# Modulated RMS norm on VectorE and ScalarE, with 1/rms kept in SBUF

## The chip, the cores and the metric

The kernel runs on one core of a Trainium2 chip. The metric is the device time of one execution in microseconds, and lower is better. Three runs of the kernel before gave 1551.14, 1551.16 and 1553.72 us; the median is 1551.16.

## What is computed

It is one inference step of a two-layer backbone on 128 context tokens and 256 latent tokens, with a model width of 1024. Each layer normalises and modulates its input twice:

```python
def rmsnorm(x, g):
    xf = x.astype(F32)
    y = xf * lax.rsqrt(jnp.mean(xf * xf, axis=-1, keepdims=True) + EPS)
    return (y * g.astype(F32)).astype(x.dtype)
...
h = rmsnorm(x, lw['norm1_g']) * (1.0 + sc1) + sh1
proj = h @ lw['w_in']
...
h2 = rmsnorm(x, lw['norm2_g']) * (1.0 + sc2) + sh2
a, b = jnp.split(h2 @ lw['w_ffn_in'], 2, axis=-1)
```

The scales `sc` and shifts `sh` come from a product of a conditioning vector with `w_mod` and differ between the context and the latent tokens. `proj` feeds three token mixers (gated linear attention, a convolution, differential attention), whose outputs are gated, projected and added to `x`; the second product feeds a gated feed-forward block, which is added too. Everything is float32.

## The kernel before

All activations lie transposed: the 128 partitions hold a slice of the width, and a tile is 128 partitions by 384 columns, columns 0 to 127 for the context tokens (`TP`) and 128 to 383 for the latent tokens. `x`, `h_hi` and `h_lo` are eight such tiles (`KD` = 8).

Each large product is made of three in a reduced format. A value is split into a high half, its rounded copy (type fp32r), and a low half, the value less the high one. TensorE adds up high x high, high x low and low x high (`mix`, L683 to L685). Weights come in pieces of 128 x 1024 (512 KB). SyncE sends for piece s into `w_raw` (two buffers, L472 to L474) when the high and the low half of piece s - 2 are made. ScalarE makes `w_hi` (`high`, L1137, in the feed-forward block L1403), GpSimd makes `w_lo` (`low`, L580), four buffers each, and TensorE gives a buffer back when it has used the piece.

The modulated norm stands ahead of two products in each layer. ScalarE squares the tiles, TensorE sums the squares over the partitions with a matrix of ones (L641), and ScalarE turns the sum into 1/rms by Ln (L1142, into `rstd` in SBUF) and Exp (L1144, into a bank of PSUM). For each tile k:

- VectorE, `times_rstd` (L1483): `xr` = `x` times 1/rms, read from PSUM, 384 columns in one TENSOR_TENSOR.
- VectorE, `modulate` (L1487): `xr` = `xr` times `eff` plus `mod`, one TENSOR_SCALAR for the context columns and one for the latent ones, in place. `eff` is gain times (1 + scale) and `mod` the shift, one value a partition.
- ScalarE, `h_high` (L1150): `h_hi` is the rounded copy of `xr`.
- GpSimd, `h_low` (L588): `h_lo` = `xr` - `h_hi`.
- TensorE waits for each tile's `h_lo` in the first product that reads it, then runs six matmuls on it.

The helper `done` makes VectorE wait for the end of the instruction that it has just issued, where the next one reads its result.

The norm runs four times. In the first norm of layer 0 the modulation vectors arrive late, so the code runs `times_rstd` for all eight tiles ahead of them, and `modulate` for all eight when `eff` is there. The other three run `modulated_norm`: `times_rstd` and `modulate` tile after tile.

The orders of the queues are written out by hand. In the first norm of a layer ScalarE's order is the high halves of pieces 0 and 1, `h_hi` of tiles 0 to 3, the high half of piece 2, `h_hi` of tiles 4 to 7, the high half of piece 3. GpSimd's order is the low halves of pieces 0 and 1, `h_lo` 0 to 5, the low half of piece 2, `h_lo` 6 and 7, the low half of piece 3. In the second norm the four weight pieces that the buffers hold are split before it, and `h_hi` 0 to 7 and `h_lo` 0 to 7 run with no weight piece in between. TensorE's order behind pieces 0 and 1 goes on with one product after the other; in layer 0 it has 8 column products with the `w_mod` loads (L626) between the pieces, and behind piece 5 a product (L958) whose result ScalarE waits for.

`xr` shares its memory with `gla_hi` and its neighbours, and `t` is a scratch tile with room for two.

Of the kernel before, what the change touches and what calls it, by code (L numbers as in the profile page):

```python
# [160 lines left out]
def memory(nc):  # L161
# [38 lines left out]
    own("conv_acc", [P, CT, AW])  # L200
    over("xr", [P, KD, T], gla)
    over("fac0", [P, 2, 2, NT, P], gla)
# [54 lines left out]
def program(nc, x_prompt, x_sample, cache_diff_k, cache_diff_v, state_gla, c, c_ctx, w_mod, b_mod, norm1_g, norm2_g,  # L257
# [3 lines left out]
    with ExitStack() as ctx:  # L261
# [46 lines left out]
        rstd_a = signal("rstd_a", 4)  # L308
        scaled = signal("scaled", 2 * KD)
        t_ready = signal("t_ready", 4 * KD)  # L310
        h_hi_ready = signal("h_hi_ready", 2 * KD)
        h_lo_ready = signal("h_lo_ready", 2 * KD)

# [260 lines left out]
        @block.gpsimd  # L574
        def _(pool):
            pool.sem_inc(lo_ready.sem, RAW)
            def low(n):
                pool.wait_ge(raw_full[n % RAW].sem, 16 * (n // RAW + 1))
                pool.wait_ge(hi_ready.sem, n + 1 + RAW)
                nc.gpsimd.tensor_tensor(m["w_lo"][:, n % SPL], m["w_raw"][:, n % RAW], m["w_hi"][:, n % SPL].bitcast(F32),  # L580
                                        ALU.subtract).then_inc(lo_ready.sem, 1)

            def h_low(l, which):
                for k in range(KD):
                    if which == 0 and k == 6:
                        low(l * PIECES + RAW)
                    pool.wait_ge(*h_hi_ready.at(l, KD * which + k + 1))
                    nc.gpsimd.tensor_tensor(m["h_lo"][:, k, :], m["xr"][:, k, :], m["h_hi"][:, k, :].bitcast(F32),  # L588
                                            ALU.subtract).then_inc(h_lo_ready.sem, 1)

            for l in range(DEPTH):
                for s in range(PIECES):
                    if s == RAW:
                        h_low(l, 0)
                    if s == FI0 + SPL:
                        h_low(l, 1)
                    if s != RAW:
                        low(l * PIECES + s)


        @block.tensor
        def _(pe):
# [74 lines left out]
            for l in range(DEPTH):  # L677
# [25 lines left out]
                def chunk_piece(s):  # L703
# [26 lines left out]
                    else:  # L730
                        for j in range(4):
                            k = 4 * half + j
                            if c == 0:
                                pe.wait_ge(*h_lo_ready.at(l, k + 1))
                            ins = mix(s, [j * 256, j * 256 + P], [out[:, 0, :], out[:, 1, :]], k, h, k == 0, k == KD - 1)
# [314 lines left out]
                for i in range(PAIRS):  # L1050
                    for half_chunk in range(4):
# [8 lines left out]
                        for j in range(4):  # L1060
                            k = 4 * half + j
                            if part_b == 0:
                                pe.wait_ge(*h_lo_ready.at(l, KD + k + 1))
                            ins = mix(s, [j * 256, j * 256 + P], [pair[part_b][:, 0, :], pair[part_b][:, 1, :]], k, h,
                                      k == 0, k == KD - 1)
# [47 lines left out]
        def _(act):  # L1113
# [18 lines left out]
            for l in range(DEPTH):  # L1132
# [6 lines left out]
                def inverse_rms(which):  # L1139
# [3 lines left out]
                    act.wait_ge(*rstd_a.at(l, 2 * which + 1))  # L1143
                    fn(ps[:, 4 * which + 2, 0:T], m["rstd"][:], ACT.Exp, scale=-0.5).then_inc(rstd_a.sem, 1)  # L1144

                def h_high(which, tiles):

                    for k in tiles:
                        act.wait_ge(*t_ready.at(l, 2 * (KD * which + k + 1)))
                        fn(m["h_hi"][:, k, :], m["xr"][:, k, :], ACT.Copy).then_inc(h_hi_ready.sem, 1)  # L1150

                def evacuate(c):
# [8 lines left out]
                    elif c == K_LR:  # L1161
                        act.wait_ge(*h_lo_ready.at(l, KD))
                        fn(m["lrT"][:], src[0:2 * RANK, 0, :], ACT.Copy).then_inc(done, 1)
# [262 lines left out]
        def _(dve):  # L1426
# [39 lines left out]
            for l in range(DEPTH):  # L1466
# [14 lines left out]

                def times_rstd(which, k):
                    done(v.tensor_tensor(m["xr"][:, k, :], m["x"][:, k, :], ps[:, 4 * which + 2, 0:T], ALU.mult), scaled)  # L1483

                def modulate(which, k):
                    for j, cols in SEGS:
                        v.tensor_scalar(m["xr"][:, k, cols], m["xr"][:, k, cols], m["eff"][:, which, k, j:j + 1],  # L1487
                                        m["mod"][:, 24 * which + k, j:j + 1], ALU.mult, ALU.add).then_inc(t_ready.sem, 1)

                def modulated_norm(which):  # L1490
                    dve.wait_ge(*rstd_a.at(l, 2 * which + 2))
                    for k in range(KD):
                        times_rstd(which, k)
                        modulate(which, k)

# [37 lines left out]
                if l == 0:  # L1533
                    dve.wait_ge(*rstd_a.at(l, 2))
                    for k in range(KD):
                        times_rstd(0, k)
                    mod_take(0, 1)
                    mod_put(0, 1)
                dve.wait_ge(mod_out.sem, vec_at[l, 1] + 1)
                mod_final(0, 16)  # L1540
                mod_gain(0)
                if l == 0:
                    for k in range(KD):
                        modulate(0, k)
                else:
                    modulated_norm(0)
                for a, b in ((0, PAD), (PAD + TP, Y_S), (Y_S + TS, YW)):
# [330 lines left out]
```

## Time and profile before

| | |
|---|---|
| median of 3 runs | 1551.16 us |
| profiled execution, its own time | 1552.03 us |
| its span, first to last instruction | 1550.2 us |
| TensorE matmul, share of the span | 94% |
| VectorE | 50% |
| ScalarE | 38% |
| GpSimd | 48% |
| mean granted TensorE clock | 0.982 of full |

The engines are PE (TensorE's matmuls), PEld (its weight loads), DVE (VectorE), ACT (ScalarE), POOL (GpSimd) and SP (SyncE, whose queue issues the loads). All times are in us unless marked ns, counted from the start of the span. A row of the timeline or of the waits names what released an engine behind the arrow.

### The profile page before, as it was taken

The page shows a single profiled execution, that of the slowest core. Times are in us where ns is not written, and L with a number is a line of the kernel's source. Part 1 is how long each engine was busy: PE and PEld are TensorE (multiplying, and loading weights), DVE is VectorE, ACT ScalarE, POOL GpSimd, SP SyncE. Part 2 cuts the span into 40 slices and gives each one's busy share as a digit, 9 for nine tenths or more (in the row PEclk, how much of TensorE's full clock was granted, in tenths as well). Part 3 has the DMA queues.
Part 4 walks back from the last instruction along what each step waited for, and adds up shares of the span by engine and source line. Part 5 has one row for each costly group of instructions (what it writes and reads, how often), then busy time and mean ns, then how long its engine had stood idle before and what let it go on. Part 6 is the DMA issues. An engine that isn't in the chain of part 4 may idle for free.

```text
span 1550.2 us, 22488 instructions
## 1 busy us (share of the span) xinstructions
PE 1460.9 (94%) x9117; PEld 1357.5 (88%) x9117; DVE 768.6 (50%) x978; ACT 594.6 (38%) x779; POOL 747.5 (48%) x324
## 2 busy tenths in 40 slices
PE   5889899999998999999988998999999989999997
PEld 2778898898997999999978888898989979999996
DVE  3369975994674111120054799489747341221002
ACT  2363344444633332332224533444445333333221
POOL 0645343443465555555545444334435655555551
PEclk9899999999999999999999999999999999999999
DMA  8746232332443454563315633243326333343331
GB/s 324 247 136 214 74 107 76 109 96 88 152 165 100 163 177 164 182 210 123 125 45 190 216 123 92 72 116 96 96 71 214 124 96 123 124 134 124 123 123 55
DMA packets 161264, 208.67 MB, mean 135 GB/s; under 512 B 9228, under 2 KB 135176, under 8 KB 161160
## 3 DMA queue, kind: packets, MB, share of 16 engines
q1 hardware_dynamic: 161160, 207.22, 41.7%
q8 instruction: 73, 1.20, 0.3%
q14 instruction: 31, 0.25, 0.0%
HBM read 204.05 MB, written 3.15 MB: 134 GB/s over the span
## 4 chain that ended last, share of the span: by engine, by line
PE 72%; DVE 14%; ACT 6%; DMA 3%; issue 2%; POOL 1%; SPq 1%; DVEq 0%; ACTq 0%; POOLq 0%
PE ps L683 20%; PE ps L685 19%; PE ps L684 19%; DVE conv_acc L1513 2%; PE ps L626 2%; DVE xr L1487 2%; ACT w_hi L1137 1%; PE ps L641 1%; DMA w_raw<-in_w_in_dram 1%; DVE gates L1781 1%; DMA mod_late<-in_w_mod_dram 1%; PE ps L727 1%; PE ps L728 1%; PE ps L729 1%; ACT gates L1377 1%
## 5 line engine op out<-in xcount | busy, mean ns | idle before, releaser
L580 POOL TENSOR_TENSOR w_lo<-w_raw,w_hi 128x1024 fp32r<-128x1024 f32 x288 | 714.0, 2481 | 738.5 <-ACT w_hi L1137 574.6
L683 PE MATMUL ps<-h_hi,w_hi 128*128 128x384 f32 x1600 | 555.2, 347 | 24.8 <-POOL h_lo L588 20.7
L685 PE MATMUL ps<-h_hi,w_lo 128*128 128x384 f32 x1600 | 540.3, 338 | 0.0
L684 PE MATMUL ps<-h_lo,w_hi 128*128 128x384 f32 x1600 | 540.2, 338 | 0.0
L1137 ACT ACTIVATE w_hi<-w_raw 128x1024 fp32r<-128x1024 f32 x200 | 211.2, 1057 | 461.6 <-PE ps L685 292.8
L683 PEld LDWEIGHTS ps<-h_hi,w_hi 128*128 128x128 f32 x1600 | 304.1, 190 | 50.3 <-issue 28.9
L684 PEld LDWEIGHTS ps<-h_lo,w_hi 128*128 128x128 f32 x1600 | 304.5, 190 | 1.7
L685 PEld LDWEIGHTS ps<-h_hi,w_lo 128*128 128x128 f32 x1600 | 304.2, 190 | 0.0
L1513 DVE SCALAR_TENSOR_TENSOR conv_acc<-conv_in,cw,conv_acc 128x399 f32<-128x399 f32 x240 | 189.6, 851 | 1.7
L1403 ACT ACTIVATE w_hi<-w_raw 128x1024 fp32r<-128x1024 f32 x88 | 93.3, 1060 | 244.6 <-PE ps L685 233.6
L1803 DVE TENSOR_TENSOR sq<-sq,ps 128x768 f32<-128x768 f32 x22 | 21.0, 954 | 273.6 <-PE ps L685 273.6
L683 PE MATMUL ps<-act_hi,w_hi 128*128 128x384 f32 x352 | 120.2, 342 | 2.3 <-issue 2.3
L1498 DVE SCALAR_TENSOR_TENSOR x<-ps,mod,x 128x128 f32<-128x128 f32 x32 | 11.2, 351 | 215.8 <-PE ps L685 215.8
L685 PE MATMUL ps<-act_hi,w_lo 128*128 128x384 f32 x352 | 117.7, 334 | 0.0
L684 PE MATMUL ps<-act_lo,w_hi 128*128 128x384 f32 x352 | 117.7, 334 | 0.0
L683 PEld LDWEIGHTS ps<-act_hi,w_hi 128*128 128x128 f32 x352 | 66.1, 188 | 4.0 <-issue 2.9
L684 PEld LDWEIGHTS ps<-act_lo,w_hi 128*128 128x128 f32 x352 | 66.1, 188 | 1.1
L685 PEld LDWEIGHTS ps<-act_hi,w_lo 128*128 128x128 f32 x352 | 66.1, 188 | 0.0
L1805 DVE TENSOR_TENSOR act_lo<-sq,act_hi 128x768 fp32r<-128x768 f32 x22 | 55.4, 2520 | 20.1 <-ACT act_hi L1410 20.1
L727 PE MATMUL ps<-w_hi,h_hi 128*128 128x256 f32 x192 | 57.0, 297 | 0.0
L729 PE MATMUL ps<-w_hi,h_lo 128*128 128x256 f32 x192 | 54.3, 283 | 0.0
L728 PE MATMUL ps<-w_lo,h_hi 128*128 128x256 f32 x192 | 54.3, 283 | 0.0
(239 smaller groups left out, 1737.4 us busy)
## 6 DMA issues: line engine op xcount, KB each, us to landing
w_raw<-in_w_in_dram SPq DMA_DIRECT2D x112, 512.0 KB, 3.6
w_raw<-in_w_ffn_in_dram SPq DMA_DIRECT2D x88, 512.0 KB, 3.5
mod_late<-in_w_mod_dram SPq DMA_DIRECT2D x64, 512.0 KB, 5.5
w_raw<-in_w_ffn_out_dram SPq DMA_DIRECT2D x44, 512.0 KB, 3.7
mod_early<-in_w_mod_dram SPq DMA_DIRECT2D x32, 512.0 KB, 4.7
w_raw<-in_w_branch_dram SPq DMA_DIRECT2D x24, 512.0 KB, 3.4
w_raw<-in_w_out_dram SPq DMA_DIRECT2D x16, 512.0 KB, 3.3
out_dram<-stage SPq DMA_DIRECT2D x6, 256.0 KB, 2.3
```

What stands on the lines that cost most here:

```text
L580: nc.gpsimd.tensor_tensor(m["w_lo"][:, n % SPL], m["w_raw"][:, n % RAW], m["w_hi"][:, n % SPL].bitcast(F32), ALU.subtract).then_inc(lo_rea ...
L626: ins = mm(ps[32 * j:32 * j + 32, bank, 0:QW], m["cond"][:, k, :], w[:, QW * j:QW * j + QW], start=k == 0, stop=k == KD - 1)
L683: mm(out, hi[:, at:at + P], rhs[0][:, k, :], start=start, stop=False)
L684: mm(out, hi[:, at:at + P], rhs[1][:, k, :], start=False, stop=False)
L685: ins = mm(out, lo[:, at:at + P], rhs[0][:, k, :], start=False, stop=stop)
L727: mm(o, x[0], w[0], start=k == 0 and tt != 1, stop=False, skip_group_check=True)
L728: mm(o, x[0], w[1], start=False, stop=False, skip_group_check=True)
L729: ins = mm(o, x[1], w[0], start=False, stop=k == KD - 1, skip_group_check=True)
L1137: fn(m["w_hi"][:, s % SPL, :], m["w_raw"][:, s % RAW, :], ACT.Copy).then_inc(hi_ready.sem, 1)
L1403: fn(m["w_hi"][:, s % SPL, :], m["w_raw"][:, s % RAW, :], ACT.Copy).then_inc(hi_ready.sem, 1)
L1513: v.scalar_tensor_tensor(acc, src, wt, acc, ALU.mult, ALU.add).then_inc(tap.sem, 1)
L1805: v.tensor_tensor(m["act_lo"][:, 2 * i:2 * i + 2, :], m["sq"][:], m["act_hi"][:, 2 * i:2 * i + 2, :].bitcast(F32), ALU.subtract).then_inc( ...
```

## The change

The product with 1/rms and the gain are done in one VectorE instruction a segment, from `x` and an `rstd` in SBUF, into the scratch `t`. ScalarE adds the shift while it makes the high half, and VectorE, not GpSimd, makes the low half, adding the shift again from `t`. GpSimd is left with the weights' low halves alone, in plain order. `t` has two buffers, so `norm_t` of tile k waits for the `h_lo` of tile k - 2. In layer 0 nothing of the norm is left ahead of the modulation vectors. The semaphores for `h_hi` and `h_lo` count two a tile.

```diff
-    over("xr", [P, KD, T], gla)
...
-            def h_low(l, which):
-                for k in range(KD):
-                    if which == 0 and k == 6:
-                        low(l * PIECES + RAW)
-                    pool.wait_ge(*h_hi_ready.at(l, KD * which + k + 1))
-                    nc.gpsimd.tensor_tensor(m["h_lo"][:, k, :], m["xr"][:, k, :], m["h_hi"][:, k, :].bitcast(F32),
-                                            ALU.subtract).then_inc(h_lo_ready.sem, 1)
-
-            for l in range(DEPTH):
-                for s in range(PIECES):
-                    if s == RAW:
-                        h_low(l, 0)
-                    if s == FI0 + SPL:
-                        h_low(l, 1)
-                    if s != RAW:
-                        low(l * PIECES + s)
+            for n in range(DEPTH * PIECES):
+                low(n)
...
-                                pe.wait_ge(*h_lo_ready.at(l, k + 1))
+                                pe.wait_ge(*h_lo_ready.at(l, 2 * (k + 1)))
...
-                    fn(ps[:, 4 * which + 2, 0:T], m["rstd"][:], ACT.Exp, scale=-0.5).then_inc(rstd_a.sem, 1)
+                    fn(m["rstd"][:], m["rstd"][:], ACT.Exp, scale=-0.5).then_inc(rstd_a.sem, 1)
...
                         act.wait_ge(*t_ready.at(l, 2 * (KD * which + k + 1)))
-                        fn(m["h_hi"][:, k, :], m["xr"][:, k, :], ACT.Copy).then_inc(h_hi_ready.sem, 1)
+                        for j, cols in enumerate((slice(0, TP), slice(TP, T))):
+                            fn(m["h_hi"][:, k, cols], m["t"][:, k % 2, cols], ACT.Identity,
+                               bias=m["mod"][:, 24 * which + k, j:j + 1]).then_inc(h_hi_ready.sem, 1)
...
-                def times_rstd(which, k):
-                    done(v.tensor_tensor(m["xr"][:, k, :], m["x"][:, k, :], ps[:, 4 * which + 2, 0:T], ALU.mult), scaled)
-
-                def modulate(which, k):
+                def norm_t(which, k):
+                    if k >= 2:
+                        dve.wait_ge(*h_lo_ready.at(l, 2 * (KD * which + k - 1)))
                     for j, cols in SEGS:
-                        v.tensor_scalar(m["xr"][:, k, cols], m["xr"][:, k, cols], m["eff"][:, which, k, j:j + 1],
-                                        m["mod"][:, 24 * which + k, j:j + 1], ALU.mult, ALU.add).then_inc(t_ready.sem, 1)
+                        done(v.scalar_tensor_tensor(m["t"][:, k % 2, cols], m["x"][:, k, cols], m["eff"][:, which, k, j:j + 1],
+                                                    m["rstd"][:, cols], ALU.mult, ALU.mult), t_ready)
+
+                def norm_low(which, k):
+                    dve.wait_ge(*h_hi_ready.at(l, 2 * (KD * which + k + 1)))
+                    for j, cols in SEGS:
+                        v.scalar_tensor_tensor(m["h_lo"][:, k, cols], m["t"][:, k % 2, cols],
+                                               m["mod"][:, 24 * which + k, j:j + 1],
+                                               m["h_hi"][:, k, cols].bitcast(F32), ALU.add, ALU.subtract
+                                               ).then_inc(h_lo_ready.sem, 1)
 
                 def modulated_norm(which):
                     dve.wait_ge(*rstd_a.at(l, 2 * which + 2))
-                    for k in range(KD):
-                        times_rstd(which, k)
-                        modulate(which, k)
+                    norm_t(which, 0)
+                    norm_t(which, 1)
+                    norm_low(which, 0)
+                    for k in range(2, KD):
+                        norm_t(which, k)
+                        norm_low(which, k - 1)
+                    norm_low(which, KD - 1)
...
                 if l == 0:
-                    dve.wait_ge(*rstd_a.at(l, 2))
-                    for k in range(KD):
-                        times_rstd(0, k)
                     mod_take(0, 1)
                     mod_put(0, 1)
...
-                if l == 0:
-                    for k in range(KD):
-                        modulate(0, k)
-                else:
-                    modulated_norm(0)
+                modulated_norm(0)
```

## Rows read from the trace of the kernel before

**Rows 1.** The page, busy time of each engine.
```profile
PE 1460.9 (94%) x9117; PEld 1357.5 (88%) x9117; DVE 768.6 (50%) x978; ACT 594.6 (38%) x779; POOL 747.5 (48%) x324
```

**Rows 2.** View of waits, all: who waited for whom, us in total, times, longest.
```profile
PE ps L683 <- POOL h_lo L588: 20.7, 20, 7.4
```

**Rows 3.** Timeline of N2: start, length, instruction, idle time before and its releaser.
```profile
488.76 0.55 DVE L1483 TENSOR_TENSOR xr<-x,ps 128x384 f32<-128x384 f32 x1 [3.44 <-ACT ps L1144]
489.35 0.67 DVE L1487 TENSOR_SCALAR xr<-xr,eff,mod 128x128 f32<-128x128 f32 x2
...
490.51 1.34 DVE L1487 TENSOR_SCALAR xr<-xr,eff,mod 128x128 f32<-128x128 f32 x2
490.65 1.06 POOL L588 TENSOR_TENSOR h_lo<-xr,h_hi 128x384 fp32r<-128x384 f32 x1 [2.67 <-ACT h_hi L1150]
...
492.49 1.07 POOL L588 TENSOR_TENSOR h_lo<-xr,h_hi 128x384 fp32r<-128x384 f32 x1 [0.79 <-ACT h_hi L1150]
...
503.63 1.00 POOL L588 TENSOR_TENSOR h_lo<-xr,h_hi 128x384 fp32r<-128x384 f32 x1 [0.79 <-ACT h_hi L1150]
...
504.68 0.44 PE L683 MATMUL ps<-h_hi,w_hi 128*128 128x384 f32 x1 [0.45 <-POOL h_lo L588]
```

**Rows 4.** N1: timeline, then busy time, granted clock and loads of two stretches.
```profile
40.98 10.99 DVE L1487 TENSOR_SCALAR xr<-xr,eff,mod 128x128 f32<-128x128 f32 x16
...
53.78 2.39 POOL L580 TENSOR_TENSOR w_lo<-w_raw,w_hi 128x1024 fp32r<-128x1024 f32 x1
...
55.03 0.33 PE L684 MATMUL ps<-h_lo,w_hi 128*128 128x384 f32 x1
...
55.20 0.34 PE L685 MATMUL ps<-h_hi,w_lo 128*128 128x384 f32 x1
...
43.00:49.00 6.00, 5.53 (x17) 5.56 (x18) 6.00 (x10) 3.27 (x6) 4.93 (x6) 0.50 0.22 83
...
56.00:79.00 23.00, 23.00 (x146) 19.33 (x143) 0.00 (x0) 10.38 (x15) 9.68 (x5) 0.93 0.95 334
```

**Rows 5.** Groups by line and shape: count, busy us, mean ns, idle before, releaser.
```profile
L1500 DVE SCALAR_TENSOR_TENSOR x<-ps,mod,x 128x256 f32<-128x256 f32 x32 | 15.5, 484 | 1.1
L1498 DVE SCALAR_TENSOR_TENSOR x<-ps,mod,x 128x128 f32<-128x128 f32 x32 | 11.2, 351 | 215.8 <-PE ps L685 215.8
L1816 DVE SCALAR_TENSOR_TENSOR x<-x,prm,rstd 128x384 f32<-128x384 f32 x8 | 4.3, 614 | 3.2 <-ACT rstd L1422 3.2
...
L1150 ACT ACTIVATE h_hi<-xr 128x384 fp32r<-128x384 f32 x32 | 16.7, 524 | 42.6 <-DVE xr L1487 42.6
L1371 ACT ACTIVATE conv_s<-conv_z,prm 128x384 f32<-128x384 f32 x8 | 4.3, 606 | 0.0
L1144 ACT ACTIVATE ps<-rstd 128x384 f32<-128x384 f32 x4 | 2.0, 495 | 0.1
```

**Rows 6.** VectorE: timeline of a waiting pair; all of L1487, ns min/median/max.
```profile
482.36 0.35 DVE L1498 SCALAR_TENSOR_TENSOR x<-ps,mod,x 128x128 f32<-128x128 f32 x1 [6.66 <-PE ps L685]
482.74 0.48 DVE L1500 SCALAR_TENSOR_TENSOR x<-ps,mod,x 128x256 f32<-128x256 f32 x1
...
L1487 DVE TENSOR_SCALAR xr<-xr,eff,mod x64: 335/406/2489, 41.0 to 1258.8; 128x128 f32<-128x128 f32 x32, 128x256 f32<-128x256 f32 x32
```

**Rows 7.** Timeline: two SBUF inputs on VectorE beside a weight split on GpSimd.
```profile
400.17 2.40 POOL L580 TENSOR_TENSOR w_lo<-w_raw,w_hi 128x1024 fp32r<-128x1024 f32 x1 [4.07 <-ACT w_hi L1137]
...
401.16 1.83 DVE L1736 SCALAR_TENSOR_TENSOR gg<-gg,subg,rstd 128x384 f32<-128x384 f32 x1 [3.86 <-ACT rstd L1218]
```

**Rows 8.** N3: timeline of SyncE's queue and of ScalarE, and one stretch.
```profile
809.62 0.37 SPq L474 DMA_DIRECT2D w_raw<-in_w_in_dram  x1
...
814.75 0.37 SPq L474 DMA_DIRECT2D w_raw<-in_w_in_dram  x1
...
828.88 1.06 ACT L1137 ACTIVATE w_hi<-w_raw 128x1024 fp32r<-128x1024 f32 x1 [2.31 <-DMA w_raw<-in_w_in_dram]
...
800.00:804.00 4.00, 4.00 (x14) 3.49 (x14) 3.93 (x7) 2.27 (x4) 2.15 (x2) 0.57 0.00 0
```

More of the change, by code:

```diff
@@ L308, in program @@
         rstd_a = signal("rstd_a", 4)
-        scaled = signal("scaled", 2 * KD)
         t_ready = signal("t_ready", 4 * KD)
-        h_hi_ready = signal("h_hi_ready", 2 * KD)
-        h_lo_ready = signal("h_lo_ready", 2 * KD)
+        h_hi_ready = signal("h_hi_ready", 4 * KD)
+        h_lo_ready = signal("h_lo_ready", 4 * KD)
         pair_read = [signal(f"pair_read{i}", PAIR_OF.count(i)) for i in range(2)]
@@ L1062, in _ @@
                             if part_b == 0:
-                                pe.wait_ge(*h_lo_ready.at(l, KD + k + 1))
+                                pe.wait_ge(*h_lo_ready.at(l, 2 * (KD + k + 1)))
                             ins = mix(s, [j * 256, j * 256 + P], [pair[part_b][:, 0, :], pair[part_b][:, 1, :]], k, h,
@@ L1161, in evacuate @@
                     elif c == K_LR:
-                        act.wait_ge(*h_lo_ready.at(l, KD))
+                        act.wait_ge(*h_lo_ready.at(l, 2 * KD))
                         fn(m["lrT"][:], src[0:2 * RANK, 0, :], ACT.Copy).then_inc(done, 1)
```

## The prediction

> **What bounds the kernel now.** I read the page first. TensorE is busy for 94% of the span [rows 1], so a shorter norm pays only where TensorE stands idle for it. The view of waits says where: TensorE's queue waited 20 times, 20.7 us in all, for `h_lo`, the low half of the normalised activations, which GpSimd writes at L588 [rows 2]. The norm runs four times (two a layer), over eight tiles each. I call them N1 (from 40.98 us), N2 (488.76), N3 (794.93) and N4 (the second of layer 1, instruction for instruction like N2), and read their timelines.
>
> In N2 VectorE multiplies a tile by 1/rms from PSUM (0.55 us), then modulates it in two TENSOR_SCALARs. The first pair takes 0.67 us. The next takes 1.34, because GpSimd's `h_lo` of the tile before runs from 490.65 for 1.06 and VectorE's second instruction ends only with it [rows 3]. So the tiles come 1.84 to 1.86 us apart (490.65, 492.49, and 503.63 for the eighth), in a ring of ScalarE, GpSimd and the held VectorE. The last `h_lo` ends at 504.63 and TensorE starts on it at 504.68. TensorE needs about 1.05 us a tile (six matmuls, 0.17 apart in [rows 4]), so it is starved through N2, N3 and N4. N1 is another case. Its products with 1/rms were made before the gains were there, and after 40.98 only the modulation is left, 10.99 us for 16 instructions [rows 4]. TensorE is then at half clock, with 0.33 us a matmul and about 1.9 a tile (17 matmuls in 5.53 us at a granted clock of 0.50), and starts the last matmul of pieces 0 and 1 at 55.20. Behind it TensorE is busy 23.00 of 23.00 us [rows 4]: no slack takes up a delay.
>
> **The change, part by part.** GpSimd loses 32 `h_lo` instructions. VectorE gets per tile T(k), two SCALAR_TENSOR_TENSORs (128 and 256 columns) from `x` and `rstd`, each waited for, and L(k), two more that write `h_lo`, with no wait between them. The order is T0 T1 L0 T2 L1 ... T7 L6 L7. ScalarE writes `h_hi` in two instructions with a bias.
>
> *VectorE.* 128 columns cost 0.351 us and 256 cost 0.484 with one input in PSUM; from SBUF alone 384 columns take 0.614, on the same line [rows 5]. A waited-for instruction follows 0.03 to 0.04 behind the end of the one before (482.36 + 0.35, then 482.74 [rows 6]); two with no wait overlap (the pair at 489.35 took 0.67, where its members take 0.335 and 0.406 singly, so 0.07 to 0.08 [rows 3, 6]). T is then 0.39 + 0.52 = 0.91, L is 0.27 + 0.52 = 0.79, and a tile is 1.70 us against 1.86. The ends of this term are 1.59 (the gap behind L overlapped too; the code waits behind each of T's) and 1.82 (no overlap).
>
> *ScalarE.* 384 columns cost 0.524 as a copy and 0.606 with a bias [rows 5]. Taking VectorE's 1 ns a column as a bound from above, and the overlap of 0.08, the pair costs 0.6 to 0.9; I take 0.8. It lies beside L(k-1) and T(k+1), 1.70 us of other work, and costs nothing there; without that cover it would cost its 0.8 a tile. At the end L7 waits 0.06 longer than L6 lasts. The exponential (0.495 [rows 5]) now writes SBUF; by the copy's 0.524 I add 0.03, with 0 and 0.1 as ends.
>
> *N2 and N4.* T0 starts at 488.79. T0, T1 and L0 make 2.61, six tiles 10.20, the wait 0.06, L7 0.75: 13.62 us. The last `h_lo` is there at 502.41, not 504.63: **2.2 us gained** in each. TensorE works on at once. No `w_lo` of GpSimd falls inside, because ScalarE's next `w_hi` stands behind all eight `h_hi` in its queue.
>
> *The port.* In N1 and N3 one does. ScalarE's copy of piece 2 stands behind `h_hi` 3, and GpSimd's `w_lo` of it, 2.4 us, no longer stands behind six `h_lo`. It meets VectorE in the middle of L3. A SCALAR_TENSOR_TENSOR of two SBUF inputs met such a `w_lo` at 401.16: 1.83 us instead of 0.61, ended 0.42 after it [rows 5, 7]. I take 2.3 us once in either norm; 0, and 4.8 if piece 3's `w_lo` meets it too, are the ends.
>
> *N3.* T7 ends at 794.96 + 1.82 + 10.20 + 2.3 = 809.3. Then come `h_hi` 7 (0.8), the `w_hi` of piece 3 (1.05), handovers (0.1) and its `w_lo` (2.4): 813.65, and SyncE sends for piece 5. It did so at 814.75, and these loads set the pace until ScalarE at 828.88 is through waiting for one [rows 8]. **1.05 us gained.** Piece 4's load goes out at 804.7, not 809.62 [rows 8], but what it feeds waits for ScalarE's and GpSimd's order behind piece 3.
>
> *N1.* The products with 1/rms, hidden before, now lie on the path. L7 ends at 40.98 + 13.62 + 2.3 = 56.9 and L6 at 56.05; TensorE, with two tiles to do from there, starts its last matmul at 58.0, not 55.20: **2.8 us lost**. Piece 3's `w_lo` slips from 53.78 [rows 4] to 57.3, and pieces 5 to 7 with it, but TensorE, itself late, still reaches each after it is ready. In N3 the granted clock fell in a starved stretch (0.57 of full from 800 to 804 [rows 8]). The same in N1 would make the last tiles some 0.3 us later; I add 0.2.
>
> The sum: -2.2 - 2.2 - 1.05 + 2.8 + 0.2 = **-2.45 us**. The profiled execution took 1552.03 us (span 1550.2), 0.87 above the median of the runs, 1551.16. I carry the difference over: 1548.7 us. About 0.2%, 3.1 us, is what a measurement of this kernel can tell from no change.
>
> **A rule weighed.** In the rows two VectorE instructions with no wait between overlap by 0.08 us, and behind a wait 0.03 to 0.04 lie between [rows 3, 6]. The Trainium skill (VectorE: DVE Perf Modes, "The DRAIN you can't avoid") has it that the pipe drains either way: eight chained copies took the same with a semaphore after each as with one at the end. By it L would cost what T costs, 0.91, and the sum would be about 0.4 us, not -2.45.
>
> **The rivals.** With p us a tile on VectorE each norm moves by 6 (p - 1.70), and all four by 24 times it.
>
> *No overlap*, p = 1.82: +2.9, the sum 0.4, 1551.6 us. For it: L's output is of another type (fp32r) than in the rows that I read. Against it: the pair in [rows 3]. Chance 0.12.
>
> *More gained.* Either piece 4's load, 4.9 us sooner, carries through N3, 3.85 more (1544.9), or N1's loss is taken up behind it, 2.8 more (1545.9). For the first: those loads are what ScalarE waits for [rows 8]. Against: by the code piece 5 waits for piece 3's halves. Against the second: 23.00 of 23.00 us [rows 4]. Were VectorE not held by `w_lo` at all, 4.6 us would be saved, but [rows 7] shows it held. Chance 0.20 together.
>
> *Slower.* VectorE now carries what GpSimd did, in one queue, with three handovers a tile: T waits for an older `h_lo`, L for T and for both halves of `h_hi`. If it stalls at them, p rises. The change breaks even at p = 1.80 and is 3.1 us slower from p = 1.93; at 2.0 the sum is +4.75, 1555.9 us. For it: the ring of before was one of handovers too. Against: each wait on ScalarE has 1.70 us of VectorE's own work in front. Chance 0.07.
>
> **How the numbers follow.** The forecast has 0.61. Its own spread, by p and the port, is -5.1 to +0.4 (1.59 to 1.82), most of it between -4 and -1, and some 0.3 of it lies beyond -3.1. Faster by over 0.2%: 0.61 x 0.3 + 0.20 = 0.38. Slower: 0.07. Within: 0.55. The range runs from 1545.6, which takes in the second way of more gained, to 1551.7, which takes in no overlap; the slower case and the largest gains stay out.
>
> **What would show it.** In the profile after: T and L 1.70 us a tile in N2, none of them held; `h_lo` 7 there 13.6 us after the first T starts (15.9 before); TensorE's waits for `h_lo` now on VectorE; one VectorE instruction of some 2.8 us in L3 of N1 and of N3; N1's last matmul of piece 1 at 58.0; in N3 piece 5's load 18.8 us after the first T (19.8 before). Wrong would be a pitch of 1.8 or more, a second held instruction, a TensorE that catches up behind N1, or stretches between the norms that change length.

## The result and the profile after

The change made the kernel faster: 1545.28 us, the median of six runs, against 1551.78 us for the kernel before in the same comparison. The ratio is 0.9957, 95% interval 0.9945 to 0.9970: 6.5 us, where 2.45 were forecast, and 0.3 us below the range. The profiled execution took 1545.8 us (span 1544.0), the one of before 1552.03 (span 1550.2).

First the changed kernel's page, busy time of each engine:

```profile
PE 1456.4 (94%) x9117; PEld 1354.0 (88%) x9117; DVE 764.5 (50%) x1010; ACT 603.5 (39%) x811; POOL 716.0 (46%) x292
```

GpSimd lost 32 us of work and VectorE did not become busier [rows 1]: four short instructions a tile replace one product and two modulations that were held. The view of waits of the changed kernel has, for [rows 2]:

```profile
PE ps L667 <- DVE h_lo L1478: 20.1, 21, 7.6
```

The releaser is now VectorE. The sum is almost the old 20.7: N1 waits longer (9.6 us against 7.4), the others less. Its groups by line and shape:

```profile
L1478 DVE SCALAR_TENSOR_TENSOR h_lo<-t,mod,h_hi 128x256 fp32r<-128x256 f32 x32 | 19.5, 610 | 0.0
L1135 ACT ACTIVATE h_hi<-t,mod 128x256 fp32r<-128x256 f32 x32 | 15.8, 493 | 0.0
L1472 DVE SCALAR_TENSOR_TENSOR t<-x,eff,rstd 128x256 f32<-128x256 f32 x32 | 15.5, 485 | 1.1
```

The mean of 610 ns contains two held instructions of some 2.6 us; the others take 480. The timeline of N2 in the changed kernel, which answers to [rows 3]:

```profile
492.32 1.78 DVE L1472 SCALAR_TENSOR_TENSOR t<-x,eff,rstd 128x128 f32<-128x128 f32 x4 [3.47 <-ACT rstd L1128]
494.14 0.75 DVE L1478 SCALAR_TENSOR_TENSOR h_lo<-t,mod,h_hi 128x128 fp32r<-128x128 f32 x2
494.92 0.87 DVE L1472 SCALAR_TENSOR_TENSOR t<-x,eff,rstd 128x128 f32<-128x128 f32 x2
495.83 0.75 DVE L1478 SCALAR_TENSOR_TENSOR h_lo<-t,mod,h_hi 128x128 fp32r<-128x128 f32 x2
...
504.29 1.58 DVE L1478 SCALAR_TENSOR_TENSOR h_lo<-t,mod,h_hi 128x128 fp32r<-128x128 f32 x4
```

A pair that writes `t` takes 0.87 us, each of its members waited for; a pair that writes `h_lo`, with no wait between, 0.75. The pitch is 495.83 - 494.14 = 1.69 us, and the last `h_lo` ends 13.55 us after the first `t` starts. Now N1 and N3 of the changed kernel, in its timeline:

```profile
46.98 2.85 DVE L1478 SCALAR_TENSOR_TENSOR h_lo<-t,mod,h_hi 128x128 fp32r<-128x128 f32 x2
47.18 2.37 POOL L578 TENSOR_TENSOR w_lo<-w_raw,w_hi 128x1024 fp32r<-128x1024 f32 x1 [6.89 <-ACT w_hi L1121]
...
57.30 0.34 PE L669 MATMUL ps<-h_hi,w_lo 128*128 128x384 f32 x1
...
796.41 1.78 DVE L1472 SCALAR_TENSOR_TENSOR t<-x,eff,rstd 128x128 f32<-128x128 f32 x4 [2.32 <-ACT rstd L1128]
...
803.30 2.83 DVE L1478 SCALAR_TENSOR_TENSOR h_lo<-t,mod,h_hi 128x128 fp32r<-128x128 f32 x2
...
814.84 0.37 SPq L472 DMA_DIRECT2D w_raw<-in_w_in_dram  x1
...
829.13 1.06 ACT L1121 ACTIVATE w_hi<-w_raw 128x1024 fp32r<-128x1024 f32 x1 [2.42 <-DMA w_raw<-in_w_in_dram]
```

In each, one pair is held to 2.8 us by a `w_lo` that starts inside it (at 47.18 and at 803.50).

**Where the rest went.** Both kernels run the same 9117 matmuls in the same order, so the time between two of them can be compared. Named by their time in the first profile of before, stretches in us (the first two kernels have further profiles from runs below):

| stretch | before, 3 profiles | changed, 2 profiles | mean difference |
|---|---|---|---|
| 0 to 40 | 40.4, 38.3, 38.2 | 39.7, 39.7 | +0.7 |
| 40 to 88 (N1) | 44.6, 44.6, 44.6 | 48.1, 47.8 | +3.3 |
| 88 to 200 | 112.1, 111.9, 111.8 | 110.5, 112.3 | -0.6 |
| 440 to 470 | 29.9, 30.6, 32.6 | 32.2, 30.9 | +0.5 |
| 486 to 506 (N2) | 19.8, 19.8, 19.8 | 17.7, 17.7 | -2.1 |
| 793 to 830 (N3) | 37.0, 36.8, 37.3 | 35.4, 35.4 | -1.6 |
| 1208 to 1230 | 22.0, 20.3, 23.1 | 18.4, 18.8 | -3.2 |
| 1247 to 1266 (N4) | 19.0, 19.0, 19.0 | 16.9, 16.9 | -2.1 |
| 1536 to the end | 14.2, 14.2, 14.2 | 13.3, 13.3 | -0.9 |

All others agree to 0.3 us. The four norms are worth -2.5, the forecast's -2.45, but in part by luck: N1 lost 0.3 more than was forecast and N3 gained 0.5 more. Two stretches without any changed code, the last one and that from 1208 to 1230 us, bring -4.1. The latter is the end of layer 1's merge of the three branches (N_BR loop), where TensorE waits for the last gate sum. Its row before, then in the changed kernel (the second profile of it has 0.63 us idle there):

```profile
1211.80 0.41 PE L683 MATMUL ps<-h_hi,w_hi 128*128 128x384 f32 x1 [2.23 <-DVE h_lo L1785]
```
```profile
1210.19 0.41 PE L667 MATMUL ps<-h_hi,w_hi 128*128 128x384 f32 x1 [0.25 <-DVE h_lo L1775]
```

### The profile page after: what moved, and what is told of

Read it like the earlier page. It is cut to its first block, busy times and chain, and to the rows that moved or that the text cites. A ratio compares the mean times of both kernels' runs of the same rounds, so it can differ in the third digit from the quotient of the medians.

```text
span 1544.0 us, 22548 instructions
## 1 busy us (share of the span) xinstructions
PE 1456.4 (94%) x9117; PEld 1354.0 (88%) x9117; DVE 764.5 (50%) x1010; ACT 603.5 (39%) x811; POOL 716.0 (46%) x292
## 4 chain that ended last, share of the span: by engine, by line
PE 72%; DVE 15%; ACT 6%; DMA 3%; issue 2%; POOL 1%; SPq 0%; DVEq 0%; ACTq 0%; POOLq 0%
PE ps L667 20%; PE ps L668 19%; PE ps L669 19%; DVE conv_acc L1510 2%; PE ps L610 2%; DVE t L1472 2%; PE ps L625 2%; ACT w_hi L1121 1%; DVE h_lo L1478 1%; DVE gates L1771 1%; DMA w_raw<-in_w_in_dram 1%; PE ps L711 1%; POOL w_lo L578 1%; PE ps L713 1%; PE ps L712 1%
## 5 line engine op out<-in xcount | busy, mean ns | idle before, releaser
L1495 DVE SCALAR_TENSOR_TENSOR x<-ps,mod,x 128x128 f32<-128x128 f32 x32 | 11.2, 351 | 215.7 <-PE ps L669 215.7
```

## Experiments

### Which norm brings what

The kernels below have the old code for some norms and the new for the others, by a table `NEW` of (layer, norm). The old `h_lo` and `h_hi` count two on their semaphores. Shown is a part of the edit of the kernel with N2 and N4 new:

```diff
+NEW = ((0, 1), (1, 1))
...
+                    if s == FI0 + SPL and (l, 1) not in NEW:
+                        h_low(l, 1)
...
+                    if (l, which) not in NEW:
+                        for k in range(KD):
+                            times_rstd(which, k)
+                            modulate(which, k)
+                        return
```

A null test came first, the kernel before against itself.

> The kernel before, unchanged, as a null test and for a second profile of it. Question: my four norms account for about -2.6 us between the two profiles, but the kernels differ by 6.5 us in the median (1551.8 against 1545.3). Theory A (the part that the norms do not explain belongs to the kernel before: the instruction streams between the norms meet at other moments, which sets who takes the port first and where the granted clock falls, and does so the same way in every execution): ratio 1.000 +- 0.001, median within 1.5 us of 1551.8, and a profile whose spells of low clock sit where they sat in the first one (32, 73, 83, 155, 800, 838, 910, 1213, 1251 us) to within a few us. Theory B (the spells fall at random from run to run): the ratio is still 1, but of the nine places fewer than half return, and spans of single executions scatter by 2 us or more.

Measured: ratio 0.9996 (0.9986 to 1.0007). Single executions of this kernel range from 1546 to 1558 us over all comparisons, so six runs settle a median to about 1 us and one profile's sum less well. A spell of low clock is a stretch of some us in which half the full clock was granted. Four of the nine came back (82, 153, 836 and 908 us), the ones at 1213 and 1251 are gone and the others moved. Neither theory is right as put: some spells return, some don't.

> Only the second norm of each layer (N2, N4) in the new form, N1 and N3 as before. By the terms of my prediction 2 x -2.2 = -4.4 us, 1547.4 us, ratio 0.9972. Theory A (the rest, about -3.6, comes from a shift in time of the stretches behind a norm): some other sum, since N1 no longer shifts what follows by +2.8; between -2 and -7. Rival C (the second norms gain more than 2.2 each than the profile of after shows, as TensorE keeps its clock): -6 or more, ratio 0.996 or less, with N2 and N4 of 3 us each.

Measured: 1545.16 us, ratio 0.9955 (0.9938 to 0.9971), -7 us. N2 and N4 are 2.1 us shorter each in its profile, so rival C is out: the excess is not in these two norms.

> Only the first norm of layer 0 (N1) in the new form, the other three as before. By the terms of my prediction +2.8 + 0.2 = +3.0 us, 1554.8 us, ratio 1.0019. My recorded rival that the loss is taken up behind N1: 1551.8, ratio 1.000, with the loss of about 2.8 us at 88 us gone by the end of the gated linear attention of layer 0 (the first profiles show 1.75 of it going at 155 us, where the kernel before has a spell of low clock). Theory A: between -1 and +3, with matmuls of layer 1 that stand at another distance from those of before than at 200 us, although nothing is changed there.

Measured: 1.0005 (0.9992 to 1.0018), +0.8 us, though the stretch from 40 to 58 us is 2.8 longer than in the kernel before. That is no sign that N1's loss was given back. In this kernel the old norms take longer than in the kernel before (N2 20.3 us for 19.8, N3 37.9 for 37.0, N4 19.5 for 19.0; the cause is open), the stretch from 1208 to 1230 us takes 19.7 for 21.8, and the last one 13.7 for 14.2.

> All norms but the first of layer 0 in the new form. By the terms of my prediction -4.4 - 1.05 = -5.45 us, 1546.35 us, ratio 0.9965, which is 1 us above the change as made, though the change carries N1's loss of 2.8 besides. If the loss of N1 is really borne in the change as made, and the rest is fixed, this one is 2.8 us faster than it: 1542.5 us, ratio 0.9940. If N1's loss is taken up behind it: the same as the change as made, 1545.3, ratio 0.9958.

Measured: 1544.06 us, 0.9946 (0.9927 to 0.9965). By the ratios that is 1.7 us below the changed kernel, but the two intervals overlap, so this run does not tell a cost of 1 us for N1 from one of 3. By the rows N1 (40 to 88) takes 44.2 us here and 47.8 to 48.1 in the changed kernel.

> Only N2 in the new form. By the row -2.1 us in N2 (19.8 to 17.7 us between the same two matmuls): 1549.6, ratio 0.9986. N2 and N4 together gave -6.9, not -4.2. Theory G (N2, by shifting layer 1, shortens its merge, where TensorE waits 1.8 to 2.4 us at 1209 us in the five profiles with N2 new and 2.7 to 3.8 in the five with N2 old): this kernel has 1.8 to 2.4 there, and -3.4 in all, 1548.3, ratio 0.9978. Chance or another cause: 2.7 to 3.8.

> Only N4 in the new form. Nothing ahead of N4 is changed, so by the rows -2.1 us, 1549.6, ratio 0.9986, and TensorE's wait at 1209 us as in the kernel before, 2.7 to 3.8 us. If it falls to 1.8 to 2.4 here too, it cannot be N2's shift in time; then the number of instructions of the engines or chance stays.

Measured: N2 alone 0.9966 (0.9954 to 0.9978), N4 alone 0.9970 (0.9957 to 0.9983), 5.3 and 4.7 us by the ratios, for a row of 2.1 each. From the matmul at 1208 us to that at 1211 us took 2.5 us with N2 alone and 1.9 with N4 alone, so theory G fell: N4 comes behind that place, and still it was shorter. The rows have the excess: from 1208 to 1230 us 19.2 and 18.5 instead of 21.8, at the end 13.7 instead of 14.2, against 0.5 to 0.8 more in the old norms.

### The price of a wait

> The changed kernel with VectorE made to wait for the end of each of its two h_lo instructions as it does for the two that write t. By the rows of my prediction (two with no wait between overlap by 0.08 us, behind a wait 0.04 lie between) a tile takes 1.82 instead of 1.70 us and the four norms 24 x 0.12 = 2.9 us more: 1548.2, ratio 0.9976. By the rule that the pipe drains either way: no more than 0.3 us, 1545.5, ratio 0.9958, and a pitch of 1.70 in N2.

```diff
                     for j, cols in SEGS:
-                        v.scalar_tensor_tensor(m["h_lo"][:, k, cols], ...).then_inc(h_lo_ready.sem, 1)
+                        done(v.scalar_tensor_tensor(m["h_lo"][:, k, cols], ...), h_lo_ready, 2 * (KD * which + k) + j + 1)
```

Measured: 1550.55 us, 0.9996 (0.9985 to 1.0007). The 64 waits cost 5 to 6 us, nearly the whole gain; by the rows 0.9 us in N1, 1.3 in N2, 2.4 in N3 and 1.3 in N4, 5.9 in all. Its timeline in N2:

```profile
495.77 0.87 DVE L1472 SCALAR_TENSOR_TENSOR t<-x,eff,rstd 128x128 f32<-128x128 f32 x2
496.68 0.87 DVE L1478 SCALAR_TENSOR_TENSOR h_lo<-t,mod,h_hi 128x128 fp32r<-128x128 f32 x2
497.65 0.87 DVE L1472 SCALAR_TENSOR_TENSOR t<-x,eff,rstd 128x128 f32<-128x128 f32 x2
```

The `h_lo` pair takes 0.87 instead of 0.75, and the next `t` comes 0.97 behind it, not 0.78: 1.88 us a tile, 0.19 more.

> The changed kernel with no wait behind the two instructions that write t either (the next reader of t is ordered by ScalarE's h_hi). The waits on h_lo cost 0.20 us a tile and 5.3 us in all when they were added. By the same price for T: the pair takes 0.75 instead of 0.87 us, a tile about 1.54 instead of 1.69, each of N2 and N4 1.1 us shorter, the four norms 3.6 to 4.8: 1541.1 us, ratio 0.9930. Rival F (ScalarE, 0.80 us for its pair plus two handovers, ends last once VectorE waits for nothing): pitch no better than 1.69, 1545.3, ratio 0.9958. In N1 TensorE at half clock needs 1.9 us a tile, so there the gain may be half.

```diff
-                        done(v.scalar_tensor_tensor(m["t"][:, k % 2, cols], ...), t_ready)
+                        v.scalar_tensor_tensor(m["t"][:, k % 2, cols], ...).then_inc(t_ready.sem, 1)
```

Measured: 1537.78 us, 0.9907 (0.9889 to 0.9925), nearly twice the gain that was expected. Its timeline in N2, then its view of waits:

```profile
490.69 0.75 DVE L1472 SCALAR_TENSOR_TENSOR t<-x,eff,rstd 128x128 f32<-128x128 f32 x2
491.35 0.74 DVE L1478 SCALAR_TENSOR_TENSOR h_lo<-t,mod,h_hi 128x128 fp32r<-128x128 f32 x2
492.13 0.75 DVE L1472 SCALAR_TENSOR_TENSOR t<-x,eff,rstd 128x128 f32<-128x128 f32 x2
```
```profile
PE ps L667 <- DVE h_lo L1478: 12.9, 8, 7.1
```

The pitch is 1.44 us: the pair shrinks by 0.12, and `h_lo` overlaps with the end of `t` (491.35 against 490.69 + 0.75 = 491.44). N2 and N4 take 16.0 and 15.2 us, 1.7 less each than in the change as made, N3 1.4 less, and N1 2.8 less, where about half a gain was expected: 7.6 in all. ScalarE, 0.80 us a tile, did not become the limit (rival F).

> N1 in the old form, the other three norms in the new form without the waits behind t. Three quarters of the gain of the run above on top of the run with N2 to N4 new (1544.06, ratio 0.9946): 1540.9, ratio 0.9927. If N1's old form is worth its 2.8 us of the forecast beside the run above: 1539, ratio 0.992; if N1 costs about 1 us, as the runs so far say, the two runs differ by no more than 1.

Measured: 1537.99 us, 0.9899 (0.9882 to 0.9915). With N1 old or new the two agree, in the rows too (N1 45.1 and 45.2 us): without the waits the new form of N1 costs nothing. Both beat the change as made by 7 us by the medians, 8 to 9 by the ratios.

### What the other stretches hang on

> The kernel before with eight satisfied waits more at the head of GpSimd's stream, nothing else. In every profile so far GpSimd starts one of its instructions about 0.29 us late at each 128th of its recorded instructions (numbers 68, 196, 324, 452, 580). In both profiles of the kernel before, number 452 is the weight split at 1171.97 us, in the merge of layer 1, which without the delay would start 35 ns ahead of VectorE's L1781 and with it comes behind. Theory D (this lost port race makes the merge longer, and the change removed it by having fewer GpSimd instructions): now number 452 falls four splits earlier, near 1157 us; the split at 1171 starts 0.11 us behind its semaphore, TensorE's wait at 1209 us falls from 2.6-2.7 us to 0.8-1.9 us, and the time by 1.0 to 3.5 us (the last with the spell of low clock at 1213): 1549.5, ratio 0.9987. Theory B (chance): ratio 1.000 +- 0.001 and a wait at 1209 us anywhere between 0.8 and 2.7.

> The changed kernel with 24 satisfied waits more at the head of GpSimd's stream, as many as it has h_lo fewer by the merge of layer 1. Theory D: number 452 is again the split at the first gate sum of that merge, it starts about 0.4 us behind its semaphore and behind VectorE, TensorE's wait at 1209 us rises from 0.76 us to 2.6 us, and the time from 1545.3 by about 1.9 us to 1547.2, ratio 0.9970. Theory B: 1545.3, ratio 0.9958, and a wait of no fixed size.

```diff
             pool.sem_inc(lo_ready.sem, RAW)
+            for _ in range(8):
+                pool.wait_ge(lo_ready.sem, 1)
```

Measured: 0.9997 (0.9984 to 1.0010) and 0.9955 (0.9940 to 0.9969). Two satisfied waits make one instruction, so the shifts were four and twelve. The first moved the late start off the split at 1171.97 us, and the 1208 to 1211 us took 2.7, against 3.6 to 4.9 in the kernel before; the second missed the split that it aimed at, and the stretch stayed at 2.0. No effect on the time can be told, and theory D in this form, one lost race, is not shown. In the first, the stretch from 1208 to 1230 us was 2.5 us shorter than before, but that from 830 to 1208 was 2.2 longer (380.0 us for 377.9, at about 940).

> The kernel before with five products of 0.55 us (written to a scratch that nobody reads) on VectorE ahead of the modulation of N1: N1 late by 5 x 0.59 = 2.9 us, as in the changed kernel, with no other form. GpSimd's stream is as before. My term for N1's loss: +2.9 us, 1554.7. Theory E (about 1.3 us of a delay of this size is given back at 150 to 200 us, where TensorE after an idle time of 3.1 us loses a spell of full clock in the kernel before and did not in the two kernels with N1 late): +1.6 us, 1553.3, and the stretch from 150 to 200 us takes 48.6 us, not 49.9. Theory D besides: TensorE's wait at 1209 us stays at 2.6 to 2.7 us, since the streams are the old ones, which tells that the 1.9 us of the run with N1 alone new came from GpSimd's instruction count and not from the delay.

Measured: 0.9994 (0.9982 to 1.0007). It delayed nothing. Its timeline, then that of the kernel before in its first profile, then in its second:

```profile
35.20 0.17 DVE L1531 SCALAR_TENSOR_TENSOR eff<-mod,prm 128x16 f32<-128x16 f32 x1
35.41 2.90 DVE L1545 TENSOR_TENSOR t<-x,ps 128x384 f32<-128x384 f32 x5
38.35 12.82 DVE L1488 TENSOR_SCALAR xr<-xr,eff,mod 128x128 f32<-128x128 f32 x16
```
```profile
36.29 2.37 DVE L1525 TENSOR_TENSOR mod<-mod_sum,prm 128x32 f32<-128x32 f32 x1
38.69 2.25 DVE L1530 SCALAR_TENSOR_TENSOR eff<-mod,prm 128x16 f32<-128x16 f32 x1
```
```profile
35.12 0.17 DVE L1530 SCALAR_TENSOR_TENSOR eff<-mod,prm 128x16 f32<-128x16 f32 x1
```

In the first profile of the kernel before, `mod` and `eff`, 0.2 us each when free, were held 2.3 us each by the weights' low halves, which ran from 36.27 for 4.64. In its other two profiles, and here, both ended before the low halves began (at 35.65, 35.71 and 35.77), and the first modulation was held instead. Here the five products ran in time in which the first modulation would else have been held. So which instruction is held is drawn anew in each execution, and theory E was not tested. This kernel served later: five more VectorE instructions, and its last stretch was 13.3 us, not 14.2, that from 1208 to 1230 us 19.4, not 21.8, and again that from 830 to 1208 us 2.2 longer.

Four repeats then asked what belongs to a program and what is drawn anew.

> The kernel before, unchanged, a third profile. If the length of the merge's last wait belongs to the program: 3.6 to 3.8 us again between the two matmuls at 1208 and 1211 us. If it is drawn anew: anywhere from 1.8 to 3.8. Ratio 1.000 +- 0.001; three variants that should equal the kernel before came out 0.0003 to 0.0006 below 1, so a small bias of that size would show again.

> Only N4 new, the same program as before. If the wait belongs to the program: 1.9 us again, and ratio 0.997 again, 4.7 us or so, of which 2.1 in N4. If it is drawn anew: 1.8 to 3.8, and the ratio's two measurements together decide whether N4 is worth more than its 2.1 us (ratio 0.9986).

> Only N1 new, the same program as before. Its rows say +2.8 us (ratio 1.0018), its first measurement 1.0005 (+0.8 us). If a part of the loss is given back between the norms by the program itself: 1.0005 again, and a profile with no spell of low clock between 150 and 200 us and 3.0 us at 1208 to 1211. If not: the mean of both near 1.0018.

> The changed kernel, unchanged, a second profile. If the wait belongs to the program: 1.8 us again at 1208 to 1211; ratio 0.9957 again. The stretch from 454 to 470 us, 2.3 us longer than in the kernel before in the first profile because of a spell of low clock at 459.6, tells whether the spells are drawn anew: without it that stretch is 16.6 to 17 us.

| kernel | ratio (interval) | 1208 to 1211, us | 1536 to the end, us |
|---|---|---|---|
| before, third profile | 0.9999 (0.9988 to 1.0010) | 3.8, 3.6, 4.9 | 14.2, 14.2, 14.2 |
| N4 new | 0.9967 (0.9955 to 0.9979) | 1.9, 2.8 | 13.7, 13.7 |
| N1 new | 1.0012 (1.0002 to 1.0022) | 3.0, 3.5 | 13.7, 13.7 |
| changed | 0.9960 (0.9947 to 0.9972) | 1.8, 2.2 | 13.3, 13.3 |

(All profiles of each kernel are listed, the ratio is the new one.) The merge's wait varies by up to 1.3 us between executions of one program and by more between programs; the last stretch is fixed by the program. The spells are partly drawn anew. One stretch of the first and then the second profile of the changed kernel: busy time of PE, PEld, DVE, ACT and POOL, then the granted clock (0.86 and 1.00), DMA share and GB/s:

```profile
453.00:465.00 12.00, 9.45 (x46) 9.16 (x46) 3.72 (x5) 4.24 (x5) 7.81 (x3) 0.86 0.40 131
```
```profile
453.00:465.00 12.00, 9.17 (x53) 8.88 (x52) 4.89 (x5) 3.80 (x4) 6.99 (x4) 1.00 0.43 138
```

What belongs to the program was then found in the DMA view, which lists **instruction loads** in queues of their own. This is the last part of the kernel before (the first lines are the DMA share and the rate in 40 slices of its last 9 us):

```profile
DMA  0000000001999999999999999999300000000000
GB/s 0 0 0 0 0 0 0 0 0 46 346 382 392 373 373 382 392 391 364 383 400 373 373 373 400 373 355 391 137 9 9 9 0 0 0 0 0 0 0 0
...
q14 instruction: 1, 0.01, 0.2%
```

One load of 8 KB lands on the output's last transfers, and the rate trails off at 9 GB/s. In all twenty profiles of this study the last stretch follows it: 14.2 us with a load 12.4 us into it (five), 13.7 with one at 3.4 to 3.6 us (five), 13.3 with none or one at 4.1 (ten). It goes with the number of VectorE's recorded instructions, waits included: 1216 in the kernel before and 1472 in the last run below, both 64 beyond a multiple of 128, have the load at 12.4 us; 1221 has it at 4.1, 1231 at 3.4 to 3.6, and counts of 1240 to 1304 have none. The last two runs add satisfied waits in idle time, which moves the loads, and leave the norms as they are.

> The kernel before with satisfied waits in idle time (104 instructions on GpSimd at its head, 15 on VectorE and 8 on ScalarE ahead of each norm), so that each engine's instruction count stands, modulo 128, where it stands in the changed kernel; the norms are the old ones. Theory I (the place of the instruction loads is worth the part that the norms do not explain): last stretch 13.3 us instead of 14.2, no 8 KB load at 1204 us, from the matmul at 1208 to that at 1211 us below 3.3 us (3.6 to 4.9 in the three profiles of the kernel before), and 2 to 3.5 us less in all: 1549, ratio 0.998. Theory B (chance and the norms): ratio 1.000, though the last stretch may still be 13.3.

> The mirror: the changed kernel with satisfied waits so that at layer 1's merge the counts of VectorE, ScalarE and GpSimd stand where they stand in the kernel before, and VectorE's again at the end. Theory I: last stretch 14.2 us instead of 13.3, an 8 KB load near 1204 us, from the matmul at 1208 to that at 1211 us above 2.7 us (1.8 and 2.2 in the changed kernel), and 2 to 3 us more in all: 1547.8, ratio 0.9975. Theory B: 1545.5, ratio 0.9958, but for the 0.9 us of the last stretch if the load comes back there.

```diff
                 def modulated_norm(which):
+                    for _ in range(30):
+                        dve.wait_ge(start_v.sem, 1)
                     dve.wait_ge(*rstd_a.at(l, 2 * which + 2))
```

That is one of the places in the kernel before. It has 30 such waits ahead of the first norm too, 16 on ScalarE in each norm and 208 at GpSimd's head. The changed kernel has 48 at GpSimd's head, 208 on ScalarE at the start of layer 0, and on VectorE 166 near the start and 226 ahead of the last sums of layer 1.

| | before | before, loads moved | changed | changed, loads moved |
|---|---|---|---|---|
| ratio | 1 | 0.9983 | 0.9957, 0.9960 | 0.9983 |
| interval | | 0.9969 to 0.9996 | 0.9945 to 0.9970, 0.9947 to 0.9972 | 0.9969 to 0.9998 |
| 8 KB loads from 1160 to 1210 us (first profile of each, in the time of before's) | 1174.6, 1180.5, 1204.6 | 1164.8, 1180.8 | 1164.5, 1180.6 | 1174.7, 1181.3, 1205.1 |
| 1208 to 1230 us | 22.0, 20.3, 23.1 | 19.1 | 18.4, 18.8 | 22.6 |
| 1536 to the end | 14.2 | 13.35 | 13.3 | 14.2 |

With loads moved the old norms gained 2.6 us (0.6 to 4.8), and with loads put back the new norms lost 3.4 us by the medians (1545.3 to 1548.7), 3.6 to 4.0 by the ratios. Both stretches changed sides. Read the other way: with the loads about where the kernel before has them, the new norms are worth 2.6 us (0.3 to 4.8), which is the 2.45 of the forecast, and the places of the loads another 2.6; together 5.2 of the 6.5. In the merge TensorE's idle time before its next matmul is, in the first of these kernels and then in the second:

```profile
1211.20 0.41 PE L685 MATMUL ps<-h_hi,w_hi 128*128 128x384 f32 x1 [0.94 <-DVE h_lo L1793]
```
```profile
1214.80 0.41 PE L669 MATMUL ps<-h_hi,w_hi 128*128 128x384 f32 x1 [2.81 <-ACT w_hi L1123]
```

The second ends its wait with a weight half, not with the gate sum: a late piece. Behind its 2.8 us idle the granted clock fell to half, as in two of the three profiles of the kernel before, for 1.6 us more. In the DMA view of the last stretch the kernel before with moved loads has no row of a load, and the changed kernel with loads put back has one again:

```profile
q1 hardware_dynamic: 864, 1.57, 52.5%
issues: line engine op xcount, KB each, median us to landing
```
```profile
q14 instruction: 1, 0.01, 0.2%
```

For the last stretch, that it hangs on the place of a load is shown: twenty profiles, and both kernels crossed over. For the merge it is shown that its length follows the added waits, in one profile of each kernel; that a load does it is the likely cause, but neither which load nor which step of the merge is shown. A load near 1204 us alone is not enough: in the time of before, the kernel with eight waits on GpSimd has one at 1203.4 us and N4 alone one at 1202.6, and there the 1208 to 1211 us took 2.7 and 1.9. The late starts of GpSimd, which the waits move too, are not told apart from the loads. Nor does a shorter merge always show in the time: the kernel with eight waits and that with five products had it, and were not faster. The satisfied waits take some time of their own, in places where the engines were idle; N2, N3 and N4 are unchanged by them (19.8, 37.0 and 19.0 us in the kernel before with moved loads, 17.7, 35.4 and 16.9 in the changed one).

## Why the prediction was wrong

**VectorE's pitch: right.** Forecast 1.70 us, measured 1.69, with `t` at 0.91 and `h_lo` at 0.78 from start to start. ScalarE's pair took the 0.80 that was put down for it.

**The rule weighed: the row was right.** A wait after each `h_lo` made the pitch 1.88 us and took 5 to 6 us in all; without waits behind `t` the pitch was 1.44. The Trainium skill (VectorE: DVE Perf Modes, "The DRAIN you can't avoid") says of eight tensor_copy instructions that the semaphore after each costs nothing extra; here the measurement decides, and it speaks against that for these SCALAR_TENSOR_TENSORs of 128 and 256 columns. *No overlap* is out, and so is *Slower*: no stall at a handover in any norm.

**N2 and N4: right.** 2.2 us each forecast, 2.1 in the rows; the last `h_lo` after 13.55 us (13.6).

**N3: right in mechanism, a little undersized.** 1.05 forecast, 1.6 by the stretch. One pair held to 2.83, piece 5's load 18.4 us after the first `t` (18.8), ScalarE through waiting for it 32.7 us after it, 34.0 before. Piece 4's earlier load bought nothing, as argued.

**N1: right in size, with two misses on the way.** The last matmul of piece 1 came at 57.30 (58.0), and the stretch from 40 to 88 us is 3.3 longer (3.0 forecast). But the forecast let the first `t` start free at 40.98. It started at 38.06 and was held, which the text listed as a sign of error:

```profile
35.70 2.32 DVE L1527 SCALAR_TENSOR_TENSOR eff<-mod,prm 128x16 f32<-128x16 f32 x1
38.06 3.81 DVE L1472 SCALAR_TENSOR_TENSOR t<-x,eff,rstd 128x128 f32<-128x128 f32 x4
```

The four took 1.78 in N2. The low halves of two pieces hold VectorE from 35.65 for 4.64 us; before, `mod` and `eff` bore that in the first profile, here `eff` and the first `t` do. That the earlier start and the hold nearly cancel is luck. N1 alone measured +0.8 and +1.9 us, less than its row, but that is no proof that the loss is taken up: its kernel has old norms that are 1.8 us longer in all, and a merge and an end that are 2.1 to 2.7 us shorter, with 15 VectorE instructions more.

**"Stretches between the norms unchanged": wrong, and this is the step that failed.** The sum had only terms for the norms and put all else at nothing, without a reason; that stretches between the norms might change length stood in it as a sign of error, with no price. The change also adds 60 instructions to VectorE and 32 to ScalarE and takes 32 from GpSimd, which moves later instruction loads. In the kernel before, a load fell on the last output; in the changed kernel none did. That is -0.9 at the end, fixed to 0.1 us and shown. From 1208 to 1230 us it is about -3.2, in three profiles against two, and the stretch crossed over with the loads; how a load does it there stays open. With the loads put back the change is worth 2.6 us, not 6.5. The profile of before had it: its page counts 31 loads in queue 14, and its DMA view shows one in the last stretch.

**The rivals.** *More gained* had 1544.9 or 1545.9, next to the result, but neither of its mechanisms is what happened, so the near number is no support for it.

## What to carry to other kernels

A change that adds or removes instructions moves the instruction loads of that engine behind it. Before a gain or loss of 1 to 3 us is put down to the changed code, look in the DMA view for loads near waits and at the end, and test the old kernel with satisfied waits added in idle time. And where VectorE's instructions don't read each other's results, leave out the wait between them: here 64 waits were worth more than the whole change.

## What the runs showed of the hardware

- A wait for the end of each of two VectorE instructions costs about 0.1 us each (a pair takes 0.87 us instead of 0.75), by which the next one does not overlap.
- GpSimd started its recorded instructions 68, 196, 324, 452 and 580 some 0.43 us behind the end of the high half that they had waited for, the others 0.14, in kernels with different instructions at these numbers: each 128th.
- An 8 KB load of 0.31 us during the last output transfers made the end 0.9 us later (14.2 us against 13.3).
- Spells at half clock are partly drawn anew. Up to the first matmul behind 40 us, three profiles of the same kernel had 11.2, 4.2 and 4.5 us at half clock, and 14, 0 and 0 of the first 175 matmuls started in them. The Trainium skill (TensorE: Matmul & The Clock Gate, "Part 1: The HAM clock gate (the "warmup" mystery)") says that the same kernel starts with a different number of slow matmuls from run to run. At the very start no run here shows it, as the rows have a granted clock of 1.00 up to 32 us in all three; for this later spell the traces agree.
- A starved stretch is not always slow: N2 had no spell in the first two profiles of the kernel before and one, at 494 us, in the third, with the same 19.8 us.
